# Router stage of a two-layer backbone: squares, logits, block tables and first gathers reordered

**Trace summary.** How to read it: one execution, slowest core, us unless ns; L and a number is a source line. 1 busy time by engine, 2 the same in 40 slices (tenths; PEclk the granted TensorE clock), 3 DMA queues, 4 the chain that set the end, 5 groups by cost and what they waited for, 6 DMA issues and landing times. The chain is left out here.

```text
span 2999.9 us, 33409 instructions
## 1 busy us (share of the span) xinstructions
PE 2549.1 (85%) x12303; PEld 1501.1 (50%) x12304; DVE 688.8 (23%) x1584; ACT 588.1 (20%) x1226; POOL 222.8 (7%) x369
## 2 busy tenths in 40 slices
PE   7988989899999993977898959788889975877776
PEld 3554456454444443544454536646668863444443
DVE  1234341550111015000000032433341124000002
ACT  3232200651000011111111122320351010111111
POOL 5000000000000000111111200000000001111111
PEclk8989999999999995999999979899999997999997
DMA  7201102113555341899989532111114463999991
GB/s 250 70 29 49 42 1 71 21 36 139 197 202 210 128 167 73 353 419 419 407 348 391 205 113 81 54 56 42 43 43 129 152 259 159 420 419 415 410 407 50
DMA packets 186392, 561.04 MB, mean 187 GB/s; under 512 B 24058, under 2 KB 129080, under 8 KB 133824
## 3 DMA queue, kind: packets, MB, share of 16 engines
q1 hardware_dynamic: 170816, 536.04, 46.6%
q0 software_dynamic: 14656, 20.68, 2.1%
q10 hardware_dynamic: 832, 3.15, 0.3%
HBM read 562.40 MB, written 22.02 MB: 195 GB/s over the span
## 5 line engine op out<-in xcount | busy, mean ns | idle before, releaser
L1851 PE MATMUL banks<-arena,Y 128*64 128x256 f32 x4352 | 498.5, 385 | 106.5 <-DMA arena<-in_moe_w_gate_dram 55.7
L1851 PEld LDWEIGHTS banks<-arena,Y 128*64 128x64 f32 x4352 | 325.4, 138 | 302.4 <-issue 106.4
L560 PE MATMUL banks<-hT,arena 128*128 128x512 f32 (+1 forms) x1216 | 449.8, 527 | 26.1 <-ACTq L358 12.9
L560 PEld LDWEIGHTS banks<-hT,arena 128*128 128x128 f32 x1216 | 234.8, 195 | 227.5 <-issue 203.8
L1455 PE MATMUL banks<-hT,arena 128*128 128x512 f32 (+1 forms) x1024 | 337.0, 487 | 0.4 <-ACTq L358 0.4
L1455 PEld LDWEIGHTS banks<-hT,arena 128*128 128x128 f32 x1024 | 193.4, 190 | 140.7 <-issue 127.6
L1866 PE MATMUL banks<-arena,scr 128*64 128x512 f32 x1088 | 254.7, 610 | 6.5 <-ACT scr L1885 5.9
L1455 PE MATMUL banks<-Y,arena 128*128 128x512 f32 (+1 forms) x512 | 170.3, 486 | 0.0
L1896 DVE TENSOR_TENSOR scr<-scr,banks 128x256 f32<-128x256 f32 x68 | 28.6, 421 | 543.5 <-PE banks L1851 543.5
L1866 PEld LDWEIGHTS banks<-arena,scr 128*64 128x64 f32 x1088 | 78.9, 139 | 135.1 <-issue 117.6
L1455 PEld LDWEIGHTS banks<-Y,arena 128*128 128x128 f32 x512 | 97.3, 190 | 67.8 <-issue 61.2
(11 more groups left out here) (343 smaller groups left out, 2439.7 us busy)
## 6 DMA issues: line engine op xcount, KB each, us to landing
arena<-in_moe_w_gate_dram SPq DMA_DIRECT2D x59, 2048.0 KB, 15.1
arena<-in_moe_w_up_dram SPq DMA_DIRECT2D x59, 2048.0 KB, 15.2
arena<-in_moe_w_down_dram SPq DMA_DIRECT2D x59, 2048.0 KB, 15.1
arena<-in_w_in_dram SPq DMA_DIRECT2D x76, 1024.0 KB, 5.2
arena<-in_w_ada_dram SPq DMA_DIRECT2D x48, 1024.0 KB, 6.2
arena<-in_w_branch_dram SPq DMA_DIRECT2D x32, 512.0 KB, 3.4
arena<-in_w_out_dram SPq DMA_DIRECT2D x8, 1024.0 KB, 4.9
arena<-moe_outputs POOLq DMA_DIRECT2D x6, 1024.0 KB, 7.0
```

The costliest lines, as they stand in the source:

```text
L560: last = pe.matmul(bank[:, t["t0"]:], w, hT[:, k, t["t0"]:], start=(k == 0), stop=(k == KT - 1))
L1851: last = pe.matmul(ps[2 + j][BLK * q:BLK * q + BLK, 0:256], x, third(h, j)[:, 512 * k + 256 * q:512 * k + 256 * q + 256], start=(k == 0), ...
```

**Old kernel.**

| what | value |
|---|---|
| time, median of 3 | 2990.06 us (2989.03 to 3001.77) |
| profiled execution: time, span | 3002.02 us, 2999.9 us |
| TensorE busy | 2549.1 us, 85% |
| VectorE busy | 688.8 us, 23% |
| ScalarE busy | 588.1 us, 20% |
| GpSimd busy | 222.8 us, 7% |
| DMA moved | 561.04 MB, mean 187 GB/s |
| mean granted TensorE clock | 0.944 |

**Reference program.**

```python
xs = xs + mod_l[2] * merge_branches((yl_a, yl_b, yl_c, yl_d), pl[9], w_branch[l], w_out[l])
hl2 = modulate(rmsnorm(xs, norm2_g[l]), mod_l[3], mod_l[4])
...
def hier_moe(h, w_group, b_group, w_router, b_router, w_gate, w_up, w_down):
    g_logits = (h @ w_group + b_group).astype(jnp.float32)          # 4 groups
    grp = jnp.argmax(g_logits, axis=-1)
    p_grp = jnp.max(jax.nn.softmax(g_logits, axis=-1), axis=-1, keepdims=True)
    e_logits = (h @ w_router + b_router)...                         # 32 experts, 8 in a group
    top_v, top_i = lax.top_k(e_in, 2)                               # e_in: those of the chosen group
    gates = p_grp * jax.nn.softmax(top_v, axis=-1)
    # tokens sorted by expert, each expert's list padded to whole blocks
    yb = (jax.nn.silu(xblk @ w_gate[e]) * (xblk @ w_up[e])) @ w_down[e]   # for each block
    # returned for each token: the sum of gate * yb over its two experts
```

**Patch.** The sum of squares of stream tile j is put between the output tiles, two tiles behind. The logits are computed as each hidden tile arrives, ahead of the turning, into a bank per token tile; ScalarE alone takes the turned tiles out. The exclusive counts over token tiles are made with fewer, wider matmuls. The table of each block's expert and the list of used experts are computed on 32 partitions (an expert on each) and summed over partitions by TensorE, after the tables for the gathers. Only partition 0 of both is written. The first three gathers read their indices from the table itself, and GpSimd reads the number of blocks after them.

```diff
 def tensor_out(pe, L, book):
+    squares_summed = tensor_squares(pe, book, t0)
     for j in range(8):
...
         last.then_inc(sig("out_projected"), 1)
+        if j >= 2:
+            next(squares_summed)
+    for _ in squares_summed:
+        pass
...
+def tensor_squares(pe, book, t0):
+    b = book.base("square", KT)
+    for k in range(KT):
+        pe.wait_ge(sig("square"), b + k + 1)
+        pe.matmul(ps[4][:, t0:], ones, scr[:, k % 2, t0:], start=(k == 0), stop=(k == KT - 1))\
+          .then_inc(sig("square_summed"), 1)
+        yield
...
+def tensor_logits(pe, L):
+    tiles_ = range(lo(L) // P, TT)
+    for k in range(KT):
+        hidden_tile(pe, L, 1, k)
+        for t in tiles_:
+            last = pe.matmul(ps[4 + t][:, 0:36], hT[:, k, P * t:P * t + P], rw[:, L, k, :],
+                             start=(k == 0), stop=(k == KT - 1))
+    last.then_inc(sig("router_logits"), 1)
...
 def tensor_router(pe, L):
...
-    for t in tiles_:
-        pe.matmul(ps[5][:, 32 * t:32 * t + 32], con("upper"), both[:, t, :], start=True,
-                  stop=(t == tiles_[0]))
-        for e in range(tiles_[0], t):
-            pe.matmul(ps[5][:, 32 * t:32 * t + 32], ones, both[:, e, :], start=False, stop=(e == t - 1))
+    pe.matmul(ps[4][:, 32 * z:128], con("upper"), both[:, z:, :], start=True, stop=False)
+    for d in range(1, TT - z):
+        pe.matmul(ps[4][:, 32 * (z + d):128], ones, both[:, z:TT - d, :], start=False, stop=(d == TT - 1 - z))
...
     last.then_inc(sig("slot_rows"), 1)
+    pe.wait_ge(sig("experts_ranked"), L + 1)
+    pe.matmul(ps[5][0:1, 0:NBT], ones[0:E, 0:1], no_later, start=True, stop=True)
+    pe.matmul(ps[5][0:1, 128:128 + E], con("tok_id")[0:E, 0:1], nth_hot, start=True, stop=True)
+    pe.matmul(ps[5][0:1, 160:160 + E], first_of, nth_hot, start=True, stop=True)\
+      .then_inc(sig("experts_summed"), 1)
...
 def vector_router(dve, L):
...
-    cmp_ = hTf[:, 0:NBT * 32].rearrange("p (b e) -> p b e", b=NBT)
-    dve.tensor_tensor(cmp_, late.unsqueeze(1).to_broadcast([P, NBT, 32]),
-                      iota_blk.unsqueeze(2).to_broadcast([P, NBT, 32]), ALU.is_le)
-    dve.tensor_reduce(tf[:, 0:NBT], cmp_, AXX, ALU.add)
-    dve.tensor_scalar(tf[:, 0:NBT], tf[:, 0:NBT], 16.0, None, ALU.mult)
-    dve.tensor_copy(tab[:, :], tf)
     for i, val in ((0, pos), (1, blk)):
-        for c in range(2):
-            w = rows_of(800, 32)
-            dve.tensor_tensor(w, oh[:, z:, c, :], val, ALU.mult)
-            dve.tensor_reduce(place[:, i, z:, c:c + 1], w, AXX, ALU.add)
+        w = hTf[:, 2816 + 256 * i:2816 + 256 * i + 64 * n4].rearrange("p (t c e) -> p t c e", c=2, e=32)
+        dve.tensor_tensor(w, oh[:, z:, :, :], val.unsqueeze(2).to_broadcast([P, n4, 2, 32]), ALU.mult)
+    for i in range(2):
+        dve.tensor_reduce(place[:, i, z:, :], w, AXX, ALU.add)
...
     dve.drain().then_inc(sig("places_hot"), 1)
+    diag = hTf[0:E, 3600:3664].rearrange("p (i e) -> p i e", i=2)
+    begins, rank = hTf[0:E, 3542:3543], hTf[0:E, 3544:3545]
+    dve.tensor_tensor(diag[:, 0, :], late[0:E, :], ident[0:E, 0:E], ALU.mult)
+    dve.tensor_tensor(diag[:, 1, :], first[0:E, :], ident[0:E, 0:E], ALU.mult)
+    dve.tensor_reduce(begins, diag[:, 0, :], AXX, ALU.add)
+    dve.tensor_reduce(first_of, diag[:, 1, :], AXX, ALU.add)
+    dve.tensor_scalar(no_later, iota_blk[0:E, :], begins, None, ALU.is_ge)
+    dve.tensor_scalar(diag[:, 0, :], late[0:E, :], begins, None, ALU.is_lt)
+    dve.tensor_reduce(rank, diag[:, 0, :], AXX, ALU.add)
+    dve.tensor_scalar(nth_hot, iota32[0:E, :], rank, None, ALU.is_equal)
+    dve.drain().then_inc(sig("experts_ranked"), 1)
...
     dve.drain().then_inc(sig("moe_tables"), 1)
-    wide = Yf[:, 5120:5120 + E * 32].rearrange("p (x e) -> p x e", x=E)
-    dve.tensor_tensor(wide, late.unsqueeze(1)..., late.unsqueeze(2)..., ALU.is_lt)
-    dve.tensor_reduce(at, wide, AXX, ALU.add)
-    for i, val in ((0, iota32), (1, first)):
-        dve.tensor_tensor(wide, at.unsqueeze(1)..., iota32.unsqueeze(2)..., ALU.is_equal)
-        dve.tensor_tensor(wide, wide, val.unsqueeze(1)..., ALU.mult)
-        dve.tensor_reduce(nth(i), wide, AXX, ALU.add)
+    dve.wait_ge(sig("experts_summed"), L + 1)
+    dve.tensor_scalar(tf[0:1, 0:NBT], ps[5][0:1, 0:NBT], 16.0, None, ALU.mult)
+    dve.tensor_scalar(nth(0), ps[5][0:1, 128:128 + E], float(E - 1), None, ALU.min)
+    dve.tensor_scalar(nth(1), ps[5][0:1, 160:160 + E], float(MAXBLK - 1), None, ALU.min)
...
 def pool_moe(pool, L):
-    n = pairs(pool, L)
-    def gather(b, h):
-        pool.tensor_copy(gi[:, h:h + 1], gidx[:, b])
-        pool.drain()
+    def gather(rows, h):
         pool.indirect_dma_start(out=xrow(h), out_offset=None, in_=hrows[L],
-                                in_offset=bass.IndirectOffsetOnAxis(ap=gi[:, h:h + 1], axis=0),
+                                in_offset=bass.IndirectOffsetOnAxis(ap=rows, axis=0),
+    pool.wait_ge(sig("moe_tables"), L + 1)
     for b in range(3):
         if b == 2:
             pool.wait_ge(lk("rows_turned", L), 1)
-        gather(slice(b, b + 1), b % 2)
+        gather(gidx[:, b:b + 1], b % 2)
+    n = pairs(pool, L)
...
     tensor_out(pe, L, book)
-    tensor_rms(pe, book, t0)
-    hidden_tile(pe, L, 1)
+    tensor_logits(pe, L)
     tensor_turn(pe, book, hidden_src, 2 * (t0 // P))
...
-    scalar_turn(act, book, rows_dst(rowsY), 2 * (t0 // P))
+    scalar_turn(act, book, rows_dst(rowsY), 2 * (t0 // P), alone=True)
     act.drain()
-    act.wait_ge(sig("vector_took_turned"), book.n["turned_out"])
```

More of the change, by code:

```diff
@@ L376, in tensor_turn @@
                 if g >= g0 + 4:
-                    who = "scalar" if g % 2 == 0 else "vector"
-                    pe.wait_ge(sig(f"{who}_took_turned"), h + (g - 4) // 2 + 1)
+                    pe.wait_ge(sig("odd_turned_out" if g % 2 else "even_turned_out"), h + (g - 4) // 2 + 1)
                 for i in range(4):
@@ L381, in tensor_turn, with scalar_turn @@
                 last.then_inc(sig("turned"), 1)
-        def scalar_turn(act, book, dst, g0=0):
+        def scalar_turn(act, book, dst, g0=0, alone=False):
             b, h = book.base("turned", 8 - g0) - g0, book.base("turned_out", 4 - g0 // 2) - g0 // 2
-            for g in range(g0, 8, 2):
+            for g in range(g0, 8, 1 if alone else 2):
                 act.wait_ge(sig("turned"), b + g + 1)
                 act.activation(dst(g), ps[g % 4][:, :].rearrange("p (i t) -> p i t", i=4), ACT.Copy)\
-                   .then_inc(sig("scalar_took_turned"), 1)
+                   .then_inc(sig("odd_turned_out" if g % 2 else "even_turned_out"), 1)
         def vector_turn(dve, book, dst, g0=0):
@@ L394, in vector_turn @@
                 dve.tensor_copy(dst(g), ps[g % 4][:, :].rearrange("p (i t) -> p i t", i=4))\
-                   .then_inc(sig("vector_took_turned"), 1)
+                   .then_inc(sig("odd_turned_out"), 1)
         def xt_dst(g):
@@ L432, in scalar_rms @@
                 last.then_inc(sig("hidden"), 1)
-        def tensor_rms(pe, book, t0=0):
+        def tensor_squares(pe, book, t0):
             b = book.base("square", KT)
@@ L439, in tensor_rms @@
                   .then_inc(sig("square_summed"), 1)
+                yield
+        def tensor_rms(pe, book, t0=0):
+            for _ in tensor_squares(pe, book, t0):
+                pass
         def vector_scales(dve, L, which):
@@ L1518, in backbone @@
         iota32 = con("iota32")
+        def tensor_logits(pe, L):
[6 more added lines that the diff above has]
+            last.then_inc(sig("router_logits"), 1)
         def tensor_router(pe, L):
             tiles_ = range(lo(L) // P, TT)
-            for t in tiles_:
[L1523 to L1527, removed]
-            for t in tiles_:
-                pe.matmul(ps[5][:, 32 * t:32 * t + 32], con("upper"), both[:, t, :], start=True,
-                          stop=(t == tiles_[0]))
-                for e in range(tiles_[0], t):
-                    pe.matmul(ps[5][:, 32 * t:32 * t + 32], ones, both[:, e, :], start=False, stop=(e == t - 1))
-            for t in tiles_:
-                last = pe.matmul(ps[6][:, 0:32], ones, both[:, t, :], start=(t == tiles_[0]), stop=(t == TT - 1))
+            z = tiles_[0]
+            pe.wait_ge(sig("experts_chosen"), L + 1)
+            pe.matmul(ps[4][:, 32 * z:128], con("upper"), both[:, z:, :], start=True, stop=False)
+            for d in range(1, TT - z):
+                pe.matmul(ps[4][:, 32 * (z + d):128], ones, both[:, z:TT - d, :], start=False, stop=(d == TT - 1 - z))
+            for t in tiles_:
+                last = pe.matmul(ps[6][:, 0:32], ones, both[:, t, :], start=(t == z), stop=(t == TT - 1))
             last.then_inc(sig("experts_counted"), 1)
@@ L1539, in tensor_router @@
                     last = pe.matmul(ps[7][:, 0:3 * NBT], hot_slot(t, c), hot_blk(t, c),
-                                     start=(t == tiles_[0] and c == 0), stop=(t == TT - 1 and c == 1))
```

(80 more changed lines are left out.)

**Outcome.** Change in run time: -1.6%.

The kernel after took 2947.24 us (median of 4 runs, 2937.87 to 2951.99), against 2993.69 us for the kernel before (4 runs, 2989.03 to 3001.77): 46.45 us less. The ratio is 0.9838, with a 95% interval from 0.9811 to 0.9865. The profiled execution spans 2943.6 us; that of before spans 2999.9 us.

A forecast was written before the change was run, and what follows sets the result against it. The prediction took each layer's router to be bound by one serial chain, not bandwidth, ahead of the experts' weight stream. About 27 us in layer 0 and 20 in layer 1 made 47, a little less for waits: 2945 us, range 2930 to 2962.

The forecast's parts named there:

- The saving goes through to the end: Both routers: whatever they save moves the whole expert stage forward, since the weight stream then fills the DMA engines (share 1.01).
- Logits computed as each hidden tile arrives: Routers: at 1.14 us per tile, logits end some 2 us after the last hidden tile; about 13 us saved, 7 in layer 1.
- The place of the logits is on the path: Routers: the turning lies beside VectorE's expert choice; rows in DRAM aren't needed until the first gather.
- The passes for the block table and the merged place steps: Routers, ahead of the gather: two VectorE passes with followers give 5.4 us per layer, merged place steps about 1.5 us.
- Fewer counting matmuls: Layer 0 router: fewer counting matmuls give 2 us; in layer 1, places and counts together give 1.5 us.
- From the index tables to the first block: Routers: the list set 13.2 us in layer 0; shortened, the first gather remains, saving some 5 us, about 6 in layer 1.
- Sums of squares between the output tiles: Routers: interleaved squares give under 1 us, 0.7 us in layer 1, as the last residual tile must still be squared and summed.
- the way to a slower kernel that the forecast feared most: Output tiles: TensorE's clock drops, some 50 us take twice as long, ending near 2995 us; held unlikely, 0.02 slower by over 0.5%.

**Why the prediction was right in its time, and which terms of the sum were off.**

The forecast was 2945 us with a range from 2930 to 2962 us; it took 2947.24 us. The main cause of the gain is that the two routers, chains of small steps from the output tiles to the experts' first block, became 50.7 us shorter in the profiles (28.60 us in layer 0, 22.08 in layer 1), and that the experts' weight stream, which fills the DMA engines with a share of 1.01, starts that much earlier. The largest parts are the wait from the index tables to the first block (19.4 us in both layers), VectorE's work from the counts to the one-hot slot matrices (13.0 us) and the logits (12.8 us).

- **The saving goes through to the end.** Right. From the first block of layer 1 to the end it took 487.61 us before and 488.11 us after. With the long list of experts put back alone the routers grew by 19.8 us and the kernel by 19.2 us (one run of 2966.44 us against a median of 2947.24). Whole runs don't follow so closely elsewhere: where the turning was put ahead of the logits again, 12.7 us more in the routers went with 8.5 us more between the medians.
- **Logits computed as each hidden tile arrives, said to give 13 us in layer 0 and 7 in layer 1.** The mechanism was right and the size was not: they gave 8.27 and 4.57 us. The term took 1.14 us per hidden tile from the old logits, which ran behind the turning (the transposes that make token rows of the hidden tiles) at a mean granted clock of 0.79. At the new place TensorE had stood idle for 4.77 us, and the granted clock was 0.50, its lower level of 1.2 GHz, throughout: 1.73 us per tile (13.87 us for eight), so that the logits ended 7 us after the last hidden tile and not 2. With TensorE kept busy by unread matmuls up to the first tile the clock began at 1.00, the upper level of 2.4 GHz, and the step fell by a further 3.93 and 2.96 us, nearly what was missing. The Trainium skill, "TensorE: Matmul & The Clock Gate" (part 1, What's actually happening), says that "the default state is throttled, and activity releases the throttle"; these stretches agree, with 0.50 after the idle time and 1.00 after the unread matmuls. In one point the measurement departs from it: the logits kept TensorE busy for 13.87 us, and the clock stayed at 0.50.
- **The place of the logits is on the path.** Right. With the turning put ahead of them again the routers grew by 12.7 us, and the kernel took 2955.73 us against 2947.24.
- **The passes for the block table and the merged place steps, said to give 6.9 us in each layer (in layer 1 with the counts).** Right in size: 6.54 and 6.42 us in VectorE's work from the taking of the counts to the one-hot slot matrices, and in layer 1 0.43 us from the counts. No run puts this part back alone; the timelines show that the two passes of 2.38 us are gone. The small steps on partitions 0 to 31 that took over the table's part lie beside TensorE's matmuls with these slots (from there to the tables it took 9.77 us before and 9.50 after in layer 0).
- **Fewer counting matmuls, said to give 2 us in layer 0.** 3.66 us. TensorE's part of the step went from 6.2 us at a clock of 0.50 to 2.5 us at 0.75, with eight matmuls in place of fourteen and the turning ahead of them; the clock was not in the term. With the turning put back ahead of the logits, the same eight took 3.6 us at 0.50 and the step was 1.09 us longer: so about 2.6 us are the fewer matmuls', near the forecast. The rest came with the new order and varies: with the logits first, the step from the logits to the counts took 10.48 to 11.23 us in four profiles.
- **From the index tables to the first block, said to give 5 and 6 us.** Undersized: 9.50 and 9.91 us. The sum left some 8 us in layer 0 and 7 in layer 1 for the first gather, and 3.67 and 3.03 us were enough. In layer 0 the old gather began 7.77 us after the tables, and 6.50 us of that GpSimd stood idle between copying the indices and gathering; the sum did not ask what they were. They belong to the copy: without it the gather began 0.20 us after the tables; with the copies alone put back the gap was 6.51 us again and the block started after 10.14 us. With the long list alone put back it started after 13.36 us. So the old 13.17 us of layer 0 were two waits of similar length side by side. In layer 1 they were not: there the gap was 1.48 us, the copies alone gave 4.43 us and the long list alone 13.17 us, so the list set nearly all of the old 12.94 us and the 7 us left for the gather were too many by themselves.
- **Sums of squares between the output tiles, under 1 us.** Right: 0.36 and 0.75 us, read from the timelines alone. The granted clock of the output tiles was 1.00 before and after, so the way to a slower kernel that the forecast feared most, a drop to the lower level there, didn't come about.

The logits' 7.2 us too much and the 8.4 us too little at the first block nearly cancelled, with 1.7 us more from the counts. The total was closer than its terms were, and that is luck. So is part of the nearness of 2945 to 2947.24 us, as the whole runs moved by 46.45 us where the routers lost 50.7.

What stays open is why the stretches outside the routers differ by up to 16 us between profiles (2766.3 us before, 2760.7 us after, 2750.4 us with the copies back). No edit touches them. The one profile of the kernel before has the longest, and whether a small part of that is the change's wasn't tried.

**What to carry to other kernels.**

Where a serial stage stands in front of a bandwidth-bound one, price each small step of the chain at full value, but price a matmul that is moved behind an idle stretch at the clock it will find there, and not at the one of its old place. When two chains end at the same instruction, ask for each what the other would leave: here dropping the copies without the short list would have given nothing, and the short list without dropping the copies 3.0 us in layer 0, but 8.5 us in layer 1. And compare such changes by the stage's own instants in the trace; a saving of 10 us was clear in the timeline and could not be seen in a single whole run.

**What the runs showed of the hardware that was not expected.**

- A one-column copy on GpSimd followed by an indirect gather left 6.50 us idle between the two in layer 0 before the change, 6.51 us with the copies put back, but 1.48 us in layer 1 of both; in the loop of blocks it is 0.83 us at one place (before) and 6.67 us at another (after). Without the copy two gathers follow one another after 0.30 us. It isn't VectorE's long passes, since the gap is there without them; what it is wasn't found. The Trainium skill, "GPSIMD Engine Reference" (2.1 Instruction dispatch), gives about 6 us for the first call of a freshly loaded GpSimd routine, with no instruction of its own in the profile; no run here shows whether that is what happens, and as the gap comes again in the loop, one first call would not account for it.
- An indirect gather that was issued 0.2 us after the start of a VectorE pass with two SBUF inputs took 2.01 us on GpSimd in layer 0 and 1.99 us in layer 1, with the long list put back, 2.03 us in layer 1 of the kernel before, and 1.11 and 1.08 us in the kernel after, where only short VectorE steps ran. The Trainium skill, "SBUF — State Buffer" (Who interferes with whom), says that such a pass "contends with a GpSimd instruction that reads SBUF"; the numbers agree with that, if the gather, whose indices lie in an SBUF tile, reads them itself. The second gather of layer 0, which began 0.08 us before such a pass, took 1.02 us. All of this was off the path.
- Matmuls of 36 columns, issued as hidden tiles came, did not hold the upper clock that they were given: it was 1.00 in the first 4.4 us and 0.56 on average in the next 5 us, with TensorE busy throughout. Where it was 0.50 at their start it stayed there, for 13.87 us.
